# Two late layer norms of an encoder layer taken in three column parts, transposes moved into the last block, last output tile stored in halves

### Which function is being tuned?

```python
y = jnp.einsum('ble,ed->bld', mixed, w_out)
...
h = layer_norm(ALPHA * h + y, ln_mix_g[l], ln_mix_b[l])
h = layer_norm(ALPHA * h + swiglu(h, w_gate[l], w_up[l], w_down[l]), ln_ffn_g[l], ln_ffn_b[l])

def layer_norm(x, g, b):
    xf = x.astype(jnp.float32)
    mu = jnp.mean(xf, axis=-1, keepdims=True)
    var = jnp.mean(jnp.square(xf - mu), axis=-1, keepdims=True)
    return ((xf - mu) * lax.rsqrt(var + LN_EPS) * g + b).astype(x.dtype)
```

### What was edited?

The residual and the moments of both norms go over columns 0 to 512, 512 to 896 and 896 to 1024 in place of two halves. The transposes of block 6 are issued inside block 7's products (after 3 of its 8 steps in the output projection, after 7 of 22 in the down projection) and no longer behind them. In the middle norm the low part of weight unit 5 moves from before the second residual part to after the 8-row tile is normalised; ScalarE normalises each 128-row tile in two halves with a signal after each; the transposes of the second and third row tile alternate block by block. In the last norm the first VectorE operation of a tile writes in place in PSUM, the second reads PSUM and writes SBUF, and for the second tile it is made and stored in two halves of 512 columns.

```diff
@@ -216,6 +216,9 @@
 M_PICK_AT, M_HIGH_AT, M_LOW_AT = {36: (0, 1), 45: (2,)}, {37: (0,), 41: (1,), 47: (2,)}, {38: (0,), 44: (1,), 48: (2,)}
 
 STREAM_AT = (49, 51)
+
+
+Y_PARTS = (((0, D),), ((0, 512), (512, D)))
 
 
 def build(nc, t):
@@ -346,7 +349,7 @@
     bf, bdt, a_neg, dsk = sb("bf", [P, FH]), sb("bdt", [P, SH]), sb("a_neg", [P, SH]), sb("dsk", [P, SH])
     pscale, lnm = sb("pscale", [P, 2]), sb("ln_mix", [P, 2, KT])
     half = sb("half", [P, 2])
-    stats, mv, rstd = sb("stats", [P, 3, 2, 6]), sb("mv", [P, 3, 2]), sb("rstd", [P, 3])
+    stats, mv, rstd = sb("stats", [P, 3, 3, 6]), sb("mv", [P, 3, 2]), sb("rstd", [P, 3])
     shift = sb("shift", [P, 3])
     idle, idle_act = sb("idle", [P, 1]), sb("idle_act", [P, 1])
     fd = sb("fd", [P, 3, FH + SH])
@@ -686,11 +689,12 @@
                 sp.wait_ge(o_full, KT)
                 sp.dma_start(lng4[:, :], t["ln_ffn_g"].partition_broadcast(P)).then_inc(ln4_in, 16)
                 sp.dma_start(lnb4[:, :], t["ln_ffn_b"].partition_broadcast(P)).then_inc(ln4_in, 16)
-        for j in range(3):
-            r = P if j < 2 else OWN8
-            sp.wait_ge(*((n4b, j + 1) if j < 2 else (n4b8, 1)))
-            sp.dma_start(t["out_y"][j * P:j * P + r], xb[0:r, j, :]).then_inc(y_out, 16)
-        sp.wait_ge(y_out, 48)
+        for n, (j, (c0, c1)) in enumerate([(j, part) for j in range(2) for part in Y_PARTS[j]]):
+            sp.wait_ge(n4b, n + 1)
+            sp.dma_start(t["out_y"][j * P:(j + 1) * P, c0:c1], xb[:, j, c0:c1]).then_inc(y_out, 16)
+        sp.wait_ge(n4b8, 1)
+        sp.dma_start(t["out_y"][SLAB:OUTW], xb[0:OWN8, 2, :]).then_inc(y_out, 16)
+        sp.wait_ge(y_out, 64)
         sp.wait_ge(ko_out, 48)
         sp.wait_ge(vraw_out, 48)
         sp.wait_ge(logf_out, 32)
@@ -701,6 +705,7 @@
         sp.wait_ge(ckv_out, 64)
         sp.wait_ge(c_out, 32)
 
+    Z_PARTS = ((0, 512, KT // 2), (512, 896, KT - 1), (896, D, KT))
     MID_ORDER = (0, 1, 2)
     ROW_ORDER = (2, 0, 1)
 
@@ -1093,23 +1098,34 @@
             if b == 0:
                 out_products(0, M_ORDER[:-1])
                 out_products(1, M_ORDER[:-1])
-            out_products(b, M_ORDER[-1:] if b < 2 else M_ORDER).then_inc(o_full, 1)
+            if b == KT - 1:
+                out_products(b, M_ORDER[:3])
+                z_rows(b - 1, y_copy, z_bank, z_full)
+            out_products(b, M_ORDER[-1:] if b < 2 else M_ORDER[3:] if b == KT - 1 else M_ORDER).then_inc(o_full, 1)
             if b == 1:
                 pe.wait_ge(h8_done, 1)
                 pe.wait_ge(o_copied, FH)
-            if b:
+            if 0 < b < KT - 1:
                 z_rows(b - 1, y_copy, z_bank, z_full)
+        pe.wait_ge(z_add, 6)
         z_rows(KT - 1, y_copy, z_bank, z_full)
 
-        pe.wait_ge(z_add, 6)
-        for n, j in enumerate(MID_ORDER):
+        pe.wait_ge(z_add, 3 * len(Z_PARTS))
+        def h2_transpose(j, b):
             r = P if j < 2 else OWN8
             src = xb[0:r, H_SLOT[j], :] if j < 2 else h8[0:r, :]
-            pe.wait_ge(*((n3_act, n + 1) if n < 2 else (n3, 1)))
-            for b in H2_ORDER:
-                mm = pe.transpose(bank(b)[:, j * P:j * P + r], src[:, b * P:(b + 1) * P], ident[0:r, 0:r])
-                if n == 2:
-                    mm.then_inc(h2_tr, 1)
+            return pe.transpose(bank(b)[:, j * P:j * P + r], src[:, b * P:(b + 1) * P], ident[0:r, 0:r])
+
+        for at, b in enumerate(H2_ORDER):
+            if at % 4 == 0:
+                pe.wait_ge(n3_act, at // 4 + 1)
+            h2_transpose(0, b)
+        pe.wait_ge(n3, 1)
+        for at, b in enumerate(H2_ORDER):
+            if at % 4 == 0:
+                pe.wait_ge(n3_act, 2 + at // 4 + 1)
+            h2_transpose(1, b)
+            h2_transpose(2, b).then_inc(h2_tr, 1)
 
 
         for f in range(FT):
@@ -1142,11 +1158,13 @@
                     pe.wait_ge(s_lo_done, u + 1)
                 if b == 0:
                     pe.wait_ge(g_lo, f + 1)
+                if b == KT - 1 and f == FT // 3:
+                    z_rows(b - 1, d_add, z_bank, zf_full)
                 mm = passes(bank(b % 2)[:, 0:OUTW], chunk_of(u, c % UNIT), (a_hi[:, f, :], a_lo[:, f, :]), f == 0, f == FT - 1)
                 if c % UNIT == UNIT - 1 and f != FT - 1:
                     mm.then_inc(s_used, 1)
             mm.then_inc(d_mm, 1)
-            if b:
+            if 0 < b < KT - 1:
                 z_rows(b - 1, d_add, z_bank, zf_full)
         z_rows(KT - 1, d_add, z_bank, zf_full)
 
@@ -1428,7 +1446,9 @@
             r = P if j < 2 else OWN8
             x = xb[:, H_SLOT[j], :] if j < 2 else h8[0:OWN8, :]
             act.wait_ge(shift_done, n + 1)
-            a.activation(x, x, ACT.Identity, scale=rstd[0:r, j:j + 1], bias=shift[0:r, j:j + 1]).then_inc(n3_act, 1)
+            for u in range(2):
+                part = x[:, u * 512:(u + 1) * 512]
+                a.activation(part, part, ACT.Identity, scale=rstd[0:r, j:j + 1], bias=shift[0:r, j:j + 1]).then_inc(n3_act, 1)
         for n, b in enumerate(H2_ORDER):
             act.wait_ge(h2_tr, n + 1)
             a.activation(h2_hi[:, b, :], bank(b)[:, 0:OUTW], ACT.Identity, scale=lnm[:, 0, b:b + 1], bias=lnm[:, 1, b:b + 1]).then_inc(h2_hi_d, 1)
@@ -1457,13 +1477,13 @@
     def _(dve):
         ch = Chain(dve, dve_chain)
 
-        def moments_of(r, k, halves):
+        def moments_of(r, k, halves, groups=2):
 
             for u, x in halves:
                 ch.done(v.bn_stats(stats[0:r, k, u, :], x))
             ch.wait()
             v.memset(idle[0:1, :], 0.0)
-            ch.step(v.bn_aggr(mv[0:r, k, :], stats[0:r, k, :, :]))
+            ch.step(v.bn_aggr(mv[0:r, k, :], stats[0:r, k, 0:groups, :]))
             return v.tensor_scalar(mv[0:r, k, 1:2], mv[0:r, k, 1:2], EPS, None, ALU.add)
 
         def norm_moments(tile):
@@ -1888,27 +1908,29 @@
         def rows_of_h(j):
             return xb[:, H_SLOT[j], :] if j < 2 else h8[0:OWN8, :]
 
-        def z_add_half(j, u):
-            x = rows_of_h(j)[:, u * 512:(u + 1) * 512]
-            v.scalar_tensor_tensor(x, x, ALPHA, z_of(j)[:, u * 512:(u + 1) * 512], ALU.mult, ALU.add).then_inc(z_add, 1)
-
-        def z_half(j, u):
-            return u, rows_of_h(j)[:, u * 512:(u + 1) * 512]
+        def z_add_part(j, u):
+            c0, c1, _ = Z_PARTS[u]
+            x = rows_of_h(j)[:, c0:c1]
+            v.scalar_tensor_tensor(x, x, ALPHA, z_of(j)[:, c0:c1], ALU.mult, ALU.add).then_inc(z_add, 1)
+
+        def z_part(j, u):
+            c0, c1, _ = Z_PARTS[u]
+            return u, rows_of_h(j)[:, c0:c1]
 
 
         dve.wait_ge(h8_done, 1)
-        dve.wait_ge(z_full, KT // 2)
-        for j in MID_ORDER:
-            z_add_half(j, 0)
-        dve.wait_ge(z_add, 3)
-        for j in MID_ORDER:
-            ch.done(v.bn_stats(stats[0:out_rows(j), j, 0, :], z_half(j, 0)[1]))
-        stream_low(HR + 2)
+        for u in range(2):
+            dve.wait_ge(z_full, Z_PARTS[u][2])
+            for j in MID_ORDER:
+                z_add_part(j, u)
+            dve.wait_ge(z_add, 3 * u + 3)
+            for j in MID_ORDER:
+                ch.done(v.bn_stats(stats[0:out_rows(j), j, u, :], z_part(j, u)[1]))
         dve.wait_ge(z_full, KT)
         for n, j in enumerate(MID_ORDER):
-            z_add_half(j, 1)
-            dve.wait_ge(z_add, 4 + n)
-            moments_of(out_rows(j), j, [z_half(j, 1)]).then_inc(mom3, 1)
+            z_add_part(j, 2)
+            dve.wait_ge(z_add, 7 + n)
+            moments_of(out_rows(j), j, [z_part(j, 2)], 3).then_inc(mom3, 1)
             if n:
                 dve.wait_ge(rstd3, n)
                 shift_of(MID_ORDER[n - 1])
@@ -1916,6 +1938,7 @@
         x = rows_of_h(j)
         dve.wait_ge(rstd3, 3)
         v.tensor_scalar(x, x, mv[0:out_rows(j), j, 0:1], rstd[0:out_rows(j), j:j + 1], ALU.subtract, ALU.mult).then_inc(n3, 1)
+        stream_low(HR + 2)
         for n, b in enumerate(H2_ORDER):
             dve.wait_ge(h2_hi_d, n + 1)
             if b not in H2_ACT:
@@ -1947,6 +1970,10 @@
             while done < min(UNITS, N_OUT + N_GATE + (b + 2) * FT // UNIT + 1):
                 stream_low(done)
                 done += 1
+            if b == KT - 1:
+                dve.wait_ge(zf_full, KT - 1)
+                for j in ROW_ORDER:
+                    ch.done(v.bn_stats(stats[0:out_rows(j), j, 1, :], z_of(j)[:, 512:896]))
             dve.wait_ge(d_mm, b + 1)
             if b >= 3:
                 dve.wait_ge(zf_full, b - 2)
@@ -1959,16 +1986,17 @@
 
         dve.wait_ge(zf_full, KT)
         for n, j in enumerate(ROW_ORDER):
-            moments_of(out_rows(j), j, [(1, z_of(j)[:, 512:D])]).then_inc(mom4, 1)
+            moments_of(out_rows(j), j, [(2, z_of(j)[:, 896:D])], 3).then_inc(mom4, 1)
             if n == 1:
                 dve.wait_ge(rstd4, 1)
                 shift_of(ROW_ORDER[0])
         dve.wait_ge(ln4_in, 32)
         for n, j in enumerate(ROW_ORDER[1:]):
-            x = xb[:, j, :]
```

(6 more changed lines are left out.)

### What did one profiled run look like?

The page is one execution under the profiler, slowest core; times in us unless marked ns, Lnnn a source line. Parts: engine busy times, 40 slices in busy tenths (PEclk is TensorE's granted clock), DMA queues, the critical chain, the costliest instruction groups (busy, mean ns, idle before and its releaser), DMA issues.

```text
span 750.6 us, 12390 instructions; the slowest of 8 cores (745.6 to 750.6 us)
## 1 busy us (share of the span) xinstructions
PE 694.4 (93%) x5116; PEld 669.8 (89%) x5116; DVE 469.8 (63%) x900; ACT 265.4 (35%) x416; POOL 32.2 (4%) x55
## 2 busy tenths in 40 slices
PE   1779999999999999999979999999599999999992
PEld 1779999999999999998968878889599999999992
DVE  5669475758484864257666887686656556654435
ACT  2254242424242424325333334444543343333310
POOL 0000000000000000020210000000000000000003
PEclk9999999999999999999989999999799999999996
DMA  8852222221213101425896556764246555455301
GB/s 224 222 149 79 67 75 66 76 67 55 67 53 110 54 12 53 128 62 151 174 176 126 108 107 130 174 252 169 59 169 226 186 198 179 169 177 191 139 1 59
DMA packets 67257, 92.64 MB, mean 123 GB/s; under 512 B 34352, under 2 KB 57016, under 8 KB 61312
## 3 DMA queue, kind: packets, MB, share of 16 engines
q1 hardware_dynamic: 65248, 84.76, 40.3%
q10 hardware_dynamic: 1952, 7.08, 3.1%
HBM read 76.71 MB, written 13.15 MB: 120 GB/s over the span
## 4 chain that ended last, share of the span: by engine, by line
PE 83%; DVE 7%; SPq 4%; ACT 3%; DMA 2%; issue 2%; DVEq 0%; ACTq 0%
PE psum L798 21%; PE psum L799 21%; PE psum L800 21%; PE psum L963 5%; SPq L515 2%; PE psum L793 2%; PE psum L944 2%; PE psum L879 2%; PE psum L945 1%; SPq L598 1%; DMA wv_raw<-in_w_tok 1%; PE psum L843 1%; PE psum L862 1%; PE psum L854 1%; SPq L581 1%
## 5 line engine op out<-in xcount | busy, mean ns | idle before, releaser
L1847 DVE TENSOR_TENSOR s_lo<-s_raw,s_hi 128x2048 fp32r<-128x2048 f32 x37 | 84.8, 2292 | 72.1 <-ACT s_hi L1394 71.9
L1394 ACT ACTIVATE s_hi<-s_raw 128x2048 fp32r<-128x2048 f32 x35 | 67.0, 1914 | 112.2 <-PE psum L800 112.2
L798 PE MATMUL psum<-h_hi,s_hi 128*128 128x264 f32 x352 | 100.8, 286 | 2.2 <-DVE h_lo L1926 2.2
L799 PE MATMUL psum<-h_lo,s_hi 128*128 128x264 f32 x352 | 100.8, 286 | 0.0
L800 PE MATMUL psum<-h_hi,s_lo 128*128 128x264 f32 x352 | 100.4, 285 | 0.0
L798 PE MATMUL psum<-hT_hi,wx_hi 128*128 128x256 f32 (+1 forms) x320 | 94.4, 295 | 4.2 <-DVE hT_lo L1505 2.6
L799 PE MATMUL psum<-hT_lo,wx_hi 128*128 128x256 f32 (+1 forms) x320 | 92.4, 289 | 0.0
L800 PE MATMUL psum<-hT_hi,wx_lo 128*128 128x256 f32 (+1 forms) x320 | 92.4, 289 | 0.0
L798 PE MATMUL psum<-hT_hi,wk_hi 128*128 128x256 f32 (+2 forms) x248 | 74.1, 299 | 0.7 <-DVE wk_lo L1500 0.7
L800 PE MATMUL psum<-hT_hi,wk_lo 128*128 128x256 f32 (+2 forms) x248 | 72.5, 292 | 0.0
L799 PE MATMUL psum<-hT_lo,wk_hi 128*128 128x256 f32 (+2 forms) x248 | 72.4, 292 | 0.0
(11 more groups left out here) (271 smaller groups left out, 1532.6 us busy)
## 6 DMA issues: line engine op xcount, KB each, us to landing
s_raw<-in_w_stream SPq DMA_DIRECT2D x37, 1024.0 KB, 4.9
xb<-in_x_win ACTq DMA_DIRECT2D x13, 512.0 KB, 3.6
w_raw<-in_w_ch SPq DMA_DIRECT2D x10, 512.0 KB, 3.9
kB<-k_hi_ch SPq DMA_DIRECT2D x6, 592.0 KB
kA<-k_hi_ch SPq DMA_DIRECT2D x6, 592.0 KB, 6.7
kA<-k_lo_ch SPq DMA_DIRECT2D x6, 592.0 KB, 8.7
v_heads<-v_stage SPq DMA_DIRECT2D x16, 192.0 KB, 2.3
k_hi_ch<-kst_hi SPq DMA_DIRECT2D x8, 384.0 KB, 2.6
```

Of the source, the lines that this page charges most:

```text
L798: pe.matmul(out, lhs[0], rhs[0], start=first, stop=False)
L799: pe.matmul(out, lhs[0], rhs[1], start=False, stop=False)
L1394: a.activation(s_hi[u % HR][:, :, :], s_raw[u % RR][:, :, :], ACT.Copy).then_inc(s_hi_done, 1)
L1847: v.tensor_tensor(s_lo[u % HR][:, :, :], s_raw[u % RR][:, :, :], raw_view(s_hi[u % HR][:, :, :]), ALU.subtract).then_inc(s_lo_done, 1)
```

### How fast was the old version?

| | |
|---|---|
| time, median of 3 runs (lowest, highest) | 756.25 us (753.9, 760.6) |
| the profiled execution: time, span of its slowest core (number 4) | 752.44 us, 750.6 us |
| spans of the 8 cores | 745.6 to 750.6 us |
| busy over the span: PE, DVE, ACT, POOL | 93%, 63%, 35%, 4% |
| low part of one weight unit, 128x2048, on DVE | 2.29 us |
| middle norm: last block's products end, first gate product starts | 526.9 us, 539.6 us |
| middle norm: ScalarE's normalisation of the two 128-row tiles | 531.67 and 533.45 us, 1.24 us each |
| middle norm: granted TensorE clock in 515 to 527, 531 to 533, 537 to 539, 541 to 543, 545 to 547 us | 1.00, 0.50, 1.00, 0.50, 1.00 |
| end: moments of the last norm begin, VectorE's last operation ends, span ends | 736.5, 747.1, 750.6 us |
| end: GpSimd's two passes over the 8-row tile | 740.42 us, 2.33 us; 742.83 us, 3.21 us |

### What did the forecast say?

TensorE (93% busy) was taken to bound the kernel, standing still in the middle norm and finished before the last norm. Middle norm 3.5 us plus end 3.7 us gave 7.2 us off 756.25: 749.0 us, range 745.0 to 752.5 us.

### What happened to the run time?

The kernel now needs 0.69% less time.

The changed kernel takes 749.48 us (median of 17 runs) against 754.35 us of the kernel before (17 runs); the ratio is 0.9931, 95% interval 0.9909 to 0.9952, so 5.2 us are gone (3.6 to 6.9). The profiled execution's slowest core spans 747.2 us against 750.6 us. In some executions of either kernel one or two single cores span some 8 us more than the others and set the time. Where a profile caught this (two cores with fillers, marks at 535.84 and 535.25 us against 522 to 527 us on the other six), the core came late to the end of the output projection, ahead of most of what the change touches.

The account below looks back on a forecast made before the run.

Parts of the forecast that it names:

- The end's output operations: Last norm: a tile's second operation, reading PSUM, should take 1.3 us, not 2.84 and 2.06 us; 2.3 us saved.
- The end's moments and the store: Last norm: three moment operations save 0.43 us each, block 6's transposes cost 0.3 us; halved last store saves 0.4 us.
- The middle norm's vector work: Middle norm: three tiles each save twice 0.43 us, 2.6 us in all; 8-row tile ready at about 532.5 us.
- The transposes now run under the split: Middle norm: transposes run during the moved weight split, so gate products start about 2.7 us earlier than 539.62 us.
- If the shorter gap avoids the drop of the clock: Middle norm: clock was 0.50 in 541 to 543 us; avoiding that returns some 1.7 us, half taken.
- The moved weight split: Middle norm: the moved split (2.29 us) holds VectorE until 534.8 us; the first `h2` operation had begun at 537.56 us.
- The fear that unit 8's load would come late: Weight stream: unit 8's load starts 10 us later; if the stream then trails once, 9 us lost, 758 us; called unlikely.

### Why was the prediction right at the end of the kernel and expected too much of the middle norm?

The forecast was 749.0 us, 7.2 us off; 5.2 us came (ratio 0.9931, interval 0.9909 to 0.9952). The main cause of the measured gain is the end of the kernel: by its stages 3.4 to 3.45 us of the 4.7 us that the trace accounts for. With the end's part of the change alone the median span over cores and runs fell by 3.6 us. The middle norm gave 1.3 us where 3.5 were forecast: of the 2.2 us missing, 1.1 lie in the start of the gate products and the rest in the length of their first group. Times "after the copy" below count from the start of the last block's copy to `yT` in the output projection and are means of the 8 cores; the "first gate group" is the 48 products with the first weight unit behind the middle norm.

That 749.0 us lies within 0.5 us of the measured 749.48 us is luck. The forecast counted down from 756.25 us, the median of 3 runs; in the 17 runs beside the changed kernel the kernel before took 754.35 us, 1.9 us less, and this made up for the 2.0 us of gain that did not come.

**The end's output operations: right.** The forecast took 2.3 us from the second operation on each 128-row tile, on the reading that it was slow because both its inputs lay in SBUF while GpSimd worked on the 8-row tile. It fell from 2.84 and 2.06 us to 1.28 and 1.41 us once it read PSUM, although GpSimd's passes still ran beside it; all output operations together went from 7.43 to 5.25 us, 2.2 us. GpSimd's own last pass fell from 3.21 to 2.33 us. The Trainium skill, "SBUF — State Buffer", section "SBUF: two separate sides", has VectorE and GpSimd share a pair of ports by an exclusive lock, and a VectorE operation with two SBUF inputs contend with a GpSimd one that reads SBUF; by that rule each waits for the other, and this trace agrees, on both engines. In the kernel before, each of the two slow operations ended 1.08 us after the pass of GpSimd that was running when it began (742.75 to 743.83 us, 746.04 to 747.12 us): some 1.1 us of work behind 1.8 and 1.0 us of waiting. GpSimd's pass that began under the first of them took 0.88 us longer than its other one. No run changed this operand alone; its share of the end's gain rests on these times.

**The end's moments and the store: right, with small errors in size.** Three moment operations on 128 columns in place of 512 gave 1.04 us where 1.3 were forecast, mostly since 128 columns take 0.29 us and not 0.26 and the aggregation over three groups 0.23 us and not 0.20. Block 6's transposes, put inside block 7's products, cost 0.33 us (forecast 0.3): before, they had run while VectorE or ScalarE moved block 7. The tail behind VectorE's last operation fell by 0.56 us (forecast 0.4, for half the bytes in the last store; no run stored the tile whole with the rest of the change in place).

**The middle norm's vector work: right, 0.2 to 0.4 us too large.** The forecast had the 8-row tile normalised 2.3 us sooner and the first `h2` operation 2.7 us sooner. Measured, with the 0.33 us of moved transposes taken in: 1.9 and 2.5 us.

**"The transposes now run under the split": the step that failed.** The forecast let the gate products start 2.7 us sooner and put no price on the new order of the transposes; that holds only if they cost what they cost in groups, at half clock 0.23 us (128 rows) and 0.13 us (8 rows, 1.02 us for eight on the cores of the kernel before whose clock stayed down). But the change issues them in turn, and so a pair takes 0.60 us and not 0.36: each load of an 8-row operand starts after 0.22 us of idleness, where loads in a group follow each other without a gap. Eight pairs cost 1.9 us more. The transposes ended 10.73 us after the copy (10.51 before the change), although they began 1.9 us earlier, and became what the gate products wait for: these started 1.6 us sooner, not 2.7. With the 8-row transposes grouped ahead of the second tile's, nothing else changed, the transposes ended at 8.79 us and the products started 0.67 us sooner than in the changed kernel. With the two shapes still in turn but in different PSUM banks a pair cost 0.61 us: it is not the bank but the alternation of 128-row and 8-row operands. The Trainium skill, "TensorEngine Tiling (Array Packing)", section "Key Properties", says that changing the tiling mode drains TensorE. That an 8-row operand counts as another mode is an inference here; the pairs' 0.60 us fit such a drain and do not prove it.

**"If the shorter gap avoids the drop of the clock": the second step that failed.** The forecast booked half of 1.7 us. TensorE's wait ahead of the transposes shrank from 5.14 to 3.16 us, and yet the clock fell on all 8 cores, in this wait on 5 and up to 1 us behind it on 3. In the kernel before, it was back at 1.00 at the end of the transposes on 5 of the 8 cores and fell again up to 1 us after the first gate product, behind the wait for VectorE. In the changed kernel it stayed at 0.50 on every core through the alternating transposes and 3 to 6 us of gate products. On the slowest core, where it fell at 533.6 us (windows; PEclk is the third number from the end):

```profile
533.00:536.00 3.00, 3.00 (x14) 1.63 (x12) 2.76 (x2) 2.78 (x5) 0.21 (x1) 0.60 0.00 0
536.00:539.00 3.00, 3.00 (x11) 1.76 (x11) 2.90 (x8) 2.94 (x7) 0.00 (x0) 0.50 0.32 66
539.00:542.00 3.00, 3.00 (x15) 3.00 (x15) 2.93 (x9) 1.46 (x4) 0.00 (x0) 0.50 0.89 297
542.00:545.00 3.00, 3.00 (x19) 3.00 (x19) 2.14 (x1) 0.00 (x0) 0.00 (x0) 0.69 0.04 4
```

The first gate group took 8.45 us, 0.35 us more than before (8.10), in place of 0.85 less. How much of its length the clock makes up was shown: with filler transposes in the idle time and the 8-row ones grouped, two cores of one execution started the group at the same point, 9.78 us after the copy; with the clock at 1.00 throughout the group took 6.21 us, with a fall to 0.50 it took 8.65 us. With fillers alone the group ended 1.0 us sooner than in the changed kernel. Filling only the first gap does not hold the clock. With fillers alone it fell on 5 of the 8 cores while the alternating transposes still ran and on 3 behind them; with the 8-row transposes grouped too, it fell on 7 cores in the 2.4 us wait for VectorE that follows.

**The moved weight split.** The forecast had VectorE's low part of weight unit 5, now made behind the 8-row tile, hold VectorE up to the first `h2` operation. In the trace it does sit there (533.97 to 536.24 us), but it costs nothing: with the transposes grouped and the split put back ahead of the second residual part, `h2` started no sooner (8.09 us after the copy against 7.94 us with the transposes grouped alone), and VectorE idled 2.33 us in its place. The fear that unit 8's load would come late did not come true: the 180 us from the first gate group to the last blocks changed by 0.02 us.

What is open: whether alternation itself, beyond its length, keeps TensorE's clock from being granted. The kernels with fillers lost the clock with and without it.

### What carries over to other kernels?

Do not issue transposes of 128 and of 8 rows in turn (0.60 us a pair here, 0.36 us in groups); group them by shape, and put the small group where its input is already there. When a wait on a slow engine is shortened, ask what the freed path runs into next: here VectorE was ready sooner, and TensorE's own transposes, which had been hidden, took its place. Where VectorE and GpSimd both read SBUF at the end of a kernel, look at whether a vector operation with two SBUF inputs ends a fixed time after GpSimd's; leaving one of its operands in PSUM was the largest part of the gain here, 2.2 us of 4.7.

### What was not expected of the hardware?

A 128-row and an 8-row transpose in turn take 0.60 us at half clock against 0.23 + 0.13 us for the same two in groups of their own. At full clock, in the kernel with filler transposes, a pair took 0.41 us (530.96 to 531.37 us); with fillers and the 8-row ones grouped, eight large ones took 1.27 us and eight small ones 0.66 us, 0.24 us a pair.

```profile
530.96 0.22 PE L1119 MATMUL psum<-square,h 8*128 8x8 f32 x1
531.11 0.33 PE L1119 MATMUL psum<-square,xb 128*128 128x128 f32 x1
531.37 0.22 PE L1119 MATMUL psum<-square,h 8*128 8x8 f32 x1
```

And a vector operation on 1024 float32 columns that reads and writes the same PSUM banks took 1.28 us, as good as the same operation reading PSUM and writing SBUF in the kernel before (1.27 us).
